# Every second feed-forward weight unit issued by ScalarE on a DMA queue of its own

### Which function is being tuned?

```python
def swiglu(h, w_gate, w_up, w_down):
    return (jax.nn.silu(h @ w_gate) * (h @ w_up)) @ w_down

def reference(x, mem, ...):
    h = x
    for l in range(DEPTH):          # DEPTH = 1
        a = rmsnorm(h, norm_mix[l])
        h = h + hybrid_mixer(a, w_in[l], sinks[l], gain_a[l], gain_b[l], gain_c[l], w_out[l])
        mem_n = rmsnorm(mem, norm_mem[l])
        h = h + memory_cross_attn(rmsnorm(h, norm_xattn[l]), mem_n, wq_x[l], wk_x[l], wv_x[l], wo_x[l])
        h = h + swiglu(rmsnorm(h, norm_ffn[l]), w_gate[l], w_up[l], w_down[l])
    return rmsnorm(h, norm_final)
```

### Which lines change?

Of the feed-forward units that take their slot after TensorE has used unit 76 (`("gate", 0, 1)` is unit 75), the odd ones, 99 to 203, 53 in all, are skipped by SyncE. ScalarE issues each of them on its own queue when its loop comes to the unit whose use frees the slot, after waiting for that use. Unit u and unit u + 24 have the same slot and are both odd or both even, so each slot is filled from one queue. The last two units stay with SyncE. The even units are issued by SyncE in order, as before.

```diff
+BY_ACT = [u for u in range(UNITS) if u % 2 and RING[u][1] > AT["gate", 0, 1] and u not in QUARTERED]
 ...
         @block.sync
         def _(sp):
             for u in range(UNITS):
+                if u in BY_ACT:
+                    continue
 ...
                     w = FF_HALF[j]
                     nc.scalar.activation(gT[j % 2][:, :w], ps[:, 6 + j % 2, :w], ACT.Copy).then_inc(gT_done, 1)
+                for u in BY_ACT:
+                    slot, used, _ = RING[u]
+                    if used == v + 1:
+                        act.wait_ge(w_used, used)
+                        act.dma_start(ring(u), stream[u]).then_inc(w_landed[slot], 16)
             nc.scalar.activation(spare, eps, ACT.Sqrt)
```

### What did one profiled run look like?

How to read it: one execution, slowest core, us unless ns; L and a number is a source line. 1 busy time by engine, 2 the same in 40 slices (tenths; PEclk the granted TensorE clock), 3 DMA queues, 4 the chain that set the end, 5 groups by cost and what they waited for, 6 DMA issues and landing times.

```text
span 760.5 us, 8162 instructions; the slowest of 8 cores (756.3 to 760.5 us)
## 1 busy us (share of the span) xinstructions
PE 651.7 (86%) x3462; PEld 388.4 (51%) x3462; DVE 177.1 (23%) x298; ACT 155.9 (21%) x246; POOL 21.5 (3%) x50
## 2 busy tenths in 40 slices
PE   8999999999999999999989999666666666576666
PEld 7797877778988667868843333111111111112311
DVE  4675333332436222455510000000000000000001
ACT  4761432222224211444422000000000000000001
POOL 0120200000000000000000000000000000000000
PEclk9999999999999999999999999999999999999999
DMA  8999988329566999999999999999999999999995
GB/s 211 302 336 324 340 303 274 131 66 293 181 195 227 297 326 311 323 326 338 333 345 343 344 333 333 339 344 347 337 340 337 349 344 335 333 347 342 345 338 176
DMA packets 38053, 229.84 MB, mean 302 GB/s; under 512 B 4480, under 2 KB 6528, under 8 KB 12288
## 3 DMA queue, kind: packets, MB, share of 16 engines
q1 hardware_dynamic: 34992, 222.18, 87.4%
q10 hardware_dynamic: 3024, 7.12, 3.2%
HBM read 228.76 MB, written 0.52 MB: 301 GB/s over the span
## 4 chain that ended last, share of the span: by engine, by line
PE 59%; DMA 38%; SPq 1%; ACT 1%; DVE 0%; issue 0%; ACTq 0%
DMA slot_raw<-stream 38%; PE ps L978 12%; PE ps L980 11%; PE ps L979 11%; PE ps L1126 8%; PE ps L1107 7%; PE ps L1113 5%; PE ps L997 1%; PE ps L984 1%; PE ps L1017 1%; SPq L431 1%; SPq L397 0%; SPq L433 0%; PE ps L1050 0%; PE ps L1248 0%
## 5 line engine op out<-in xcount | busy, mean ns | idle before, releaser
L1126 PE MATMUL ps<-slot_raw,own 128*64 128x512 f32 x640 | 150.8, 608 | 52.3 <-DMA slot_raw<-stream 52.0
L978 PE MATMUL ps<-slot 128*128 128x512 f32 (+2 forms) x480 | 179.2, 373 | 1.4 <-DVE slot L717 1.4
L980 PE MATMUL ps<-slot 128*128 128x512 f32 (+2 forms) x480 | 170.2, 355 | 0.0
L979 PE MATMUL ps<-slot 128*128 128x512 f32 (+2 forms) x480 | 170.0, 354 | 0.0
L1126 PEld LDWEIGHTS ps<-slot_raw,own 128*64 128x64 f32 x640 | 42.2, 138 | 158.9 <-DMA slot_raw<-stream 84.6
L1107 PE MATMUL ps<-slot_raw,bias 128*64 128x512 f32 x352 | 85.2, 608 | 37.4 <-DMA slot_raw<-stream 37.3
L978 PEld LDWEIGHTS ps<-slot 128*128 128x128 f32 x480 | 90.5, 189 | 19.8 <-issue 6.1
L979 PEld LDWEIGHTS ps<-slot 128*128 128x128 f32 x480 | 90.6, 189 | 11.3 <-issue 1.0
L980 PEld LDWEIGHTS ps<-slot 128*128 128x128 f32 x480 | 90.5, 188 | 10.5
L962 DVE SCALAR_TENSOR_TENSOR pT<-ps,small,probs 128x512 f32<-128x512 f32 (+1 forms) x6 | 4.2, 706 | 312.9 <-PE ps L1126 264.2
L1107 PEld LDWEIGHTS ps<-slot_raw,bias 128*64 128x64 f32 x352 | 23.0, 137 | 95.0 <-DMA slot_raw<-stream 56.3
(11 more groups left out here) (136 smaller groups left out, 295.2 us busy)
## 6 DMA issues: line engine op xcount, KB each, us to landing
slot_raw<-stream SPq DMA_DIRECT2D x199, 1024.0 KB, 29.4
slot_raw<-stream SPq DMA_DIRECT2D x16, 256.0 KB, 13.4
slot_raw<-stream SPq DMA_DIRECT2D x6, 512.0 KB, 17.0
slot_raw<-x_keys SPq DMA_DIRECT2D x7, 384.0 KB, 13.4
slot_raw<-rows ACTq DMA_DIRECT2D x2, 1024.0 KB, 11.0
bias<-bias_table ACTq DMA_DIRECT2D x8, 192.0 KB, 4.5
slot_raw<-x_last SPq DMA_DIRECT2D x4, 256.0 KB, 15.3
bias<-bias_table ACTq DMA_DIRECT2D x4, 256.0 KB, 4.9
```

Of the source, the lines that this page charges most:

```text
L978: mm(dst, l_hi, r_hi, start=start, stop=False)
L979: mm(dst, l_hi, r_lo, start=False, stop=False)
L980: return mm(dst, l_lo, r_hi, start=False, stop=stop)
L1126: return mm(ps[half_of(t % 2), bank, :], own[:, k, :], ring(v)[:, quarter(t)], start=k == 0, stop=k == KT - 1)
```

### How fast was the old version?

| | before |
|---|---|
| time, median of 3 (lowest to highest) | 763.21 us (762.63 to 763.89) |
| the profiled execution | 762.44 us, span of its slowest core 760.5 us |
| spans of the eight cores | 756.3 to 760.5 us |
| granted TensorE clock, the eight cores | 0.990 to 0.998 |
| busy share: TensorE, VectorE, ScalarE, GpSimd | 86%, 23%, 21%, 3% |
| read from HBM, written (slowest core) | 228.76 MB, 0.52 MB |
| queue q1 (SyncE), share of 16 DMA engines' span | 222.18 MB, 87.4% |
| queue q10 (ScalarE), the same | 7.12 MB, 3.2% |

### What was expected?

The prediction took weight transfers to bound the feed-forward at an unchanged rate. At the end, 40 us of TensorE work against 37 us of transfers adds 3 us, plus a little for transposes and last quarters: 766.5 us, range 760 to 772.

### What happened to the run time?

Run time went up by 0.6%.

The changed kernel took 768.48 us (median of 10 runs) beside 763.64 us for the kernel before on the same chip; the ratio is 1.006, with a 95% interval of 1.0037 to 1.0082. It is slower by 0.6%, about 4.6 us. (A few executions of either kernel were disturbed; they stand in the medians, and the ratio leaves them out.) The profiled execution took 765.51 us; its cores spanned 760.1 to 763.6 us, where they had spanned 756.3 to 760.5 us. The mean over the cores rose from 758.5 to 761.8 us.

A forecast was written before the change was run, and what follows sets the result against it.

The forecast's parts named there:

- the transfers bound the feed-forward and would go on at their rate: Feed-forward where the change acts: DMA engines always busy at 344 and 341 GB/s, 3.05 us per 1 MB unit, bytes and rate unchanged.
- ScalarE's queue would be served beside SyncE's and its units would overtake: Feed-forward weight queues: ScalarE's odd units land early, as an 11.0 us transfer beside the stream did; TensorE waits for even ones.
- the odd units land early and fill the slots, so that some 12 transfers stand against 23 units of work at the end: After the last odd unit lands: some 12 transfers left, 37 us, against about 23 units of TensorE work, 40 us.
- The picture of 23 units: End of the weight stream: about 23 units of TensorE work at 1.72 us, 40 us, when some 12 transfers are left.
- TensorE would once fall behind by some 35 us: Near the start of the change's stretch: TensorE falls behind by up to a dozen units' transfers, held in slots as odd units.
- this costs about 3 us: At the end: 40 us of TensorE work against 37 us of transfers leaves 3 us more, plus a little for transposes and last quarters.
- the tail runs at the clock of before, 0.97 to 1.00: TensorE's tail after the last odd unit lands: expected to run at the earlier clock, 0.97 to 1.00.
- The strongest way to the other side, engines better fed by two queues: DMA engines: 1.5% on the rate over 270 us gives 4 us, 760 us; chance of faster by over 0.2%: 0.22.

### Why was the prediction right in its direction and wrong in its sizes?

The cause first. The change made the kernel slower, by a ratio of 1.006, because the odd units, on their own queue, ran ahead of the even ones. The transfers as a whole went on at the same rate and ended at about the same time (752.4 us instead of 751.7 us, mean of the eight cores), but at the end TensorE had two units to do for each one that was still to land, and its last product came 3.6 us behind the last landing instead of 1.1 us. With only the last 26 units given back to one queue the kernel took 762.18 us beside 762.45 us for the kernel before (ratio 0.9997, 0.9987 to 1.0008); with only the last twelve odd units on the second queue it took 766.33 us (1.0051, 1.0035 to 1.0066).

**That the transfers bound the feed-forward and would go on at their rate: right.** The DMA engines' share stayed at 1.00, with 342 and 336 GB/s after against 344 and 341 GB/s before. The Trainium skill, "DMA: Bandwidth & Descriptors", section "Issuing engines are not separate DMA queues", says that transfers started by different engines run on the same 16 DMA engines and interleave, which saves only issue time; the trace agrees, and by that rule there was nothing to win.

**That ScalarE's queue would be served beside SyncE's and its units would overtake: right.** On core 1 a unit took 46.6 us from issue to landing on ScalarE's queue and 62.8 us on SyncE's, and TensorE took units in pairs, waiting only for the even one.

**That the odd units land early and fill the slots, so that some 12 transfers stand against 23 units of work at the end: wrong in size for this kernel.** This step failed. On core 1 TensorE's last wait was for unit 194 of 206, with 12 units to do and, by the last landing at 752.2 us, 752.2 - 734.8 = 17.4 us of transfers, 5.7 units at 3.05 us. The picture of 23 units holds only where ScalarE's queue starts empty: with the last twelve odd units alone on it they landed 11.4 us after issue, and TensorE had 22 units to do. In the changed kernel an odd unit took 46.6 us from issue to landing, as others lay ahead of it in ScalarE's own queue. The trace of core 1 shows when that queue filled: the first odd unit, issued at 401.4 us, took 11.3 us and the one issued at 452.3 us took 47.4 us, and from there it stayed at 44 to 49 us. In that time TensorE, with data at hand, used 28 units at 1.7 us each and so freed slots faster than the 3.05 us in which one is filled. The prediction did not reckon with this stretch: the feed-forward begins at about 400 us and fills the last 19 or so of the profile's 40 slices, not the last 15. No run changed this stretch by itself. The same step said that TensorE would once fall behind by some 35 us: by the transposes in unit 194 it was 17.5 us later than before on core 1 (736.65 against 719.12 us) and 11.7 us on core 0 (734.17 against 722.45 us). With the last twelve odd units alone on the second queue it had fallen 36 us behind by the transposes of the chunk before, on core 1 (704.62 against 668.66 us).

**That this costs about 3 us: near, and partly by luck.** Both counts in the difference, 23 units of work and 12 transfers, were about twice the 12 and 5.7 of core 1, and so the difference came out alike. On that core 12 units took 21.3 us (734.78 to 756.11) against 17.4 us of transfers, so TensorE ended 3.9 us after the last landing, where it had ended 1.1 us after it before: 2.8 us. Over the eight cores the backlog grew by 2.5 us (from 1.1 to 3.6 us) and the last landing came 0.7 us later, 3.2 us together. Where the picture held, with the last twelve odd units alone on the second queue, 22 units took 38.6 us against 32.2 us of transfers on one core, and over the eight cores TensorE ended 5.4 us after the last landing, 4.3 us more than before. The 0.7 us is no steady cost of two queues: with the last 26 units on one queue the last landing was at 752.3 us, and no time was lost.

**The time, 766.5 us, 3.3 us above before: in the range, but too low for the change that was measured, about 4.6 us.** What it left out is that the backlog differs among the cores, and the slowest core counts. When the changed kernel was run once more, the mean of the cores rose by 3.1 us (757.9 to 761.0) and the slowest core by 4.5 us (760.5 to 765.0). In one of these executions one core ended 1.5 us after its last landing and spanned 757.0 us, another 7.9 us and 768.1 us. With the last units on one queue the cores spanned 757.0 to 760.3 us, as closely as before.

**That the tail runs at the clock of before, 0.97 to 1.00: right on core 1, and missed on others.** The last 12 units of core 1 took 21.3 us at 1.00; on a core granted 0.93 in the same place they took 22.9 us, 1.6 us more, and two cores of the profiled execution were granted 0.81 over their last 17 us and ended 4.1 and 5.8 us after their last landing. From 500 us on core 1 was granted 0.83 to 0.96. TensorE's waits had become fewer and longer, 2.3 us at the median once a pair instead of 1.2 us at each unit, and bursts behind them ran partly at the lower of its two levels, 1.2 GHz: one pair took 5.35 us where the next took 3.65 us. The Trainium skill, "TensorE: Matmul & The Clock Gate", section "HAM oscillation — how this bites in real kernels", describes bursts at the lower clock behind waits on transfers, there of about 3 to 5 us, and counts them as lost time. The trace agrees that the clock falls, here behind shorter waits too (2.39 us before the burst of 5.35 us). On the time, it was a loss only where TensorE is the one waited for, behind the last waits: with a clock of 0.86 to 0.97 in the middle and the last units on one queue the kernel lost nothing.

**The strongest way to the other side, engines better fed by two queues: did not happen.** The rate did not rise, as above.

### What carries over to other kernels?

Where transfers bound the stage, splitting them over two queues in turn brought no rate here, only another order of landing. The order matters where the stage ends: what lands ahead of its turn is work that the engine can't begin, and it all falls due behind the last transfers. If a second queue is needed for another reason, let the last ring of transfers come in the order of use, and look at the slowest core's time from its last landing to its last product, here 1.1 us against up to 7.9 us.

### What did the runs show of the hardware that I had not expected?

Halving 1 MB transfers by partitions, 64 on each queue, lowered the rate from some 340 to 274 to 279 GB/s (core 3) and made the kernel 11.5% slower, though each queue moved as many bytes as in the changed kernel; by columns, over all 128 partitions, the rate was 326 to 333 GB/s (one core, on another chip where TensorE was granted about 0.9 of its clock). The Trainium skill, "SBUF — State Buffer", section "Can I just issue two DMAs to hit both halves?", says that two concurrent transfers to the two halves of the partitions are only 6% faster than a single one of them and serialize. The run agrees that they are worse than transfers over all 128; none here went over one half alone.

The queues hold issues to a different extent: before, an issue by SyncE held it for 2.7 us at the median in the feed-forward of core 4 and the unit landed 33.7 us later; in the changed kernel ScalarE's 53 issues took 0.33 us each and none held it; with 105 halves by partitions each issue took 0.47 us, and with 105 halves by columns it was held for 2.3 us at the median and up to 9.4 us. Its arithmetic stands in the same order of instructions: a Silu began only when three such issues were through, and TensorE waited 8.18 us for what came of it.
